# The last projection of a two-block transformer layer as seven block products with operand sums made on GpSimd

### Which function is being tuned?

```python
def second_block(x, ...):
    for l in range(DEPTH):
        ...
        y = jnp.concatenate([y_a, y_b, y_c, y_d], axis=-1).astype(dt)
        x = x + _rmsnorm(y @ w_out[l], norm_mix_post[l]).astype(dt)
        h = _rmsnorm(x, norm_ffn_pre[l]).astype(dt)
        gate, up = jnp.split(h @ ffn_w_up[l], 2, axis=-1)
        gate = _causal_dwconv(gate, ffn_conv_w[l], ffn_conv_b[l])
        f = jax.nn.gelu(gate, approximate=True) * up
        x = x + _rmsnorm(f @ ffn_w_down[l], norm_ffn_post[l]).astype(dt)
    return x
```

### Which lines change?

The last projection leaves `project_and_add` for a function of its own, `ffn_down`. The 1024 tokens, the 2816 rows of the weight and the 1024 columns are each cut in two, and the four output blocks are made from seven block products (1, 2, 5, 6, 7, 3, 4) in place of eight: 7 x 11 steps of 4 token tiles by 3 matmuls, 924 in all. Four of the products take sums of weight blocks, four take sums of blocks of f. `DownSums` makes the weight sums on GpSimd during the stage of `w_out` and writes them to DRAM; GpSimd makes the sums of f in place, inside `ffn_down`. Raw weights there have four buffers. `project_and_add` loses the branches that only the last projection used.

```diff
@@ project_and_add @@
-def project_and_add(K, tag, srcT, depth, weight, gain_row, x, y, src, out, squares=False, first=None, rows=None, head=None):
+def project_and_add(K, tag, srcT, depth, weight, gain_row, x, y, src, out, squares=False, aside=None):
...
+        if aside is not None:
+
+            @block.gpsimd
+            def _(pool):
+                aside.on_gpsimd(pool)
...
+class DownSums:
+
+    def __init__(self, K, scope, sums):
+        self.K, self.sums = K, sums
+        self.landed, self.stored = [K.sem(f"t_landed{b}") for b in range(2)], K.sem("t_stored")
+        self.raw, self.out = K.sb(scope, "t_raw", [P, 2, 2, D]), K.sb(scope, "t_out", [P, 4, HALF])
+
+    def on_gpsimd(self, pool):
+        K, tt, out = self.K, self.K.nc.gpsimd.tensor_tensor, self.out
+        weight = K.A["ffn_w_down_2"][0].rearrange("(h k p) n -> p h k n", h=2, p=P)
+        target = self.sums.rearrange("m (k p) n -> p k m n", p=P)
+
+        def load(k):
+            pool.dma_start(self.raw[:, k % 2], weight[:, :, k, :]).then_inc(self.landed[k % 2], 16)
+
+        load(0)
+        for k in range(FFT // 2):
+            if k + 1 < FFT // 2:
+                load(k + 1)
+            pool.wait_ge(self.landed[k % 2], 16 * (k // 2 + 1))
+            (b11, b12), (b21, b22) = ([self.raw[:, k % 2, h, c * HALF:(c + 1) * HALF] for c in range(2)] for h in range(2))
+            if k:
+                pool.wait_ge(self.stored, 16 * k)
+            tt(out[:, 0], b12, b11, ALU.subtract)
+            tt(out[:, 2], b22, b12, ALU.subtract)
+            pool.drain()
+            tt(out[:, 1], b22, out[:, 0], ALU.subtract)
+            pool.drain()
+            tt(out[:, 3], b21, out[:, 1], ALU.subtract)
+            pool.drain()
+            pool.dma_start(target[:, k], out[:]).then_inc(self.stored, 16)
+        pool.wait_ge(self.stored, 16 * (FFT // 2))
+
+def ffn_down(K, f, head, rows, first, sums, y, src, out):
+
+    nc, A = K.nc, K.A
+    weight, gain_row = A["ffn_w_down_2"][0], A["norm_ffn_post_2"]
+    DEPTH, SLOTS, H = FFT // 2, 4, NT // 2
+    PRODUCTS = (1, 2, 5, 6, 7, 3, 4)
+    steps = [(i, k) for i in range(7) for k in range(DEPTH)]
+    LAST = len(steps) - 1
+    landed, row_landed = ([K.sem(f"fd_{n}{b}") for b in range(SLOTS)] for n in ("landed", "row_landed"))
+    x_landed = [K.sem(f"fd_x_landed{h}") for h in range(2)]
+    gain_landed, stored = K.sem("fd_gain_landed"), K.sem("fd_stored")
+    formed, rounded, split, chunked, ended, copied, c11_kept, u_made, v_made, c22_made, c12_made, c21_made, gained, squared, meaned, rooted, added = (
+        K.sem(f"fd_{n}") for n in ("formed", "rounded", "split", "chunked", "ended", "copied", "c11_kept", "u_made", "v_made", "c22_made",
+                                   "c12_made", "c21_made", "gained", "squared", "meaned", "rooted", "added"))
+    with ExitStack() as scope, nc.Block() as block:
+        w = K.sb(scope, "fd_w", [P, SLOTS, HALF])
+        w_hi, w_lo, s_hi, s_lo = (K.sb(scope, f"fd_{n}", [P, SLOTS, HALF], F32R) for n in ("w_hi", "w_lo", "s_hi", "s_lo"))
+        gain = K.sb(scope, "fd_gain", [P, D])
+        junk = K.sb(scope, "fd_junk", [P, HALF])
+        ss = K.sb(scope, "fd_ss", [P, 2, NT])
+        rstd = K.sb(scope, "fd_rstd", [P, NT])
+        left, right = slice(0, HALF), slice(HALF, D)
+
+        def block_of(depth, tokens, k):
+            c = depth * DEPTH + k
+            return (head if c < 2 else f)[:, c, tokens * HALF:(tokens + 1) * HALF]
+
+        def operand(i, k):
+            depth, tokens = {1: (0, 0), 2: (1, 0), 5: (0, 1), 6: (0, 0), 7: (0, 1), 3: (1, 0), 4: (1, 1)}[PRODUCTS[i]]
+            return block_of(depth, tokens, k)
+
+        def raw(n):
+            return first[:, n, :] if n < 2 else w[:, n % SLOTS, :]
+
+        def weight_rows(i, k):
+            m = PRODUCTS[i]
+            low, high = slice(k * P, (k + 1) * P), slice((DEPTH + k) * P, (DEPTH + k + 1) * P)
+            return {1: weight[low, left], 2: weight[high, left], 3: weight[high, right]}[m] if m <= 3 else sums[{5: 0, 6: 1, 7: 2, 4: 3}[m], low, :]
+
+        def bank(i, t):
+            return K.ps[:, (H if PRODUCTS[i] in (5, 3) else 0) + t, :]
+
+        def x_tile(t):
+            at = 2 + 2 * (t % H)
+            return f[:, at:at + 2, right if t < H else left]
+
+        def wait_end(eng, i, t):
+            if t == H - 1 and i < 6:
+                eng.wait_ge(chunked, DEPTH * (i + 1))
+            else:
+                eng.wait_ge(ended, (H - 1) * i + t + 1)
+
+        @block.sync
+        def _(sp):
+            def load(n):
+                i, k = steps[n]
+                if n >= SLOTS + 2:
+                    sp.wait_ge(split, 2 * (n - SLOTS) + 1)
+                sp.dma_start(w[:, n % SLOTS, :], weight_rows(i, k)).then_inc(landed[n % SLOTS], 16)
+
+            def load_rows(c):
+                before = (c - 2) // SLOTS
+                if before:
+                    sp.wait_ge(row_landed[c % SLOTS], 16 * before)
+                sp.dma_start(f[:, c, :], rows[c * P:(c + 1) * P, :]).then_inc(row_landed[c % SLOTS], 16)
+
+            def load_x(h):
+                for t in range(h * H, (h + 1) * H):
+                    sp.dma_start(x_tile(t), src[t * P:(t + 1) * P, :].rearrange("p (h n) -> p h n", h=2)).then_inc(x_landed[h], 16)
+
+            for n in range(2, 6):
+                load_rows(n)
+                load(n)
+            for n in range(6, LAST + 1):
+                load(n)
+                if n < FFT:
+                    load_rows(n)
+                if n == FFT:
+                    sp.dma_start(gain[:], gain_row.to_broadcast([P, D])).then_inc(gain_landed, 16)
+                if n == 5 * DEPTH + SLOTS + 1:
+                    sp.wait_ge(split, 2 * 5 * DEPTH)
+                    load_x(0)
+            sp.wait_ge(formed, 4 * DEPTH)
+            sp.wait_ge(split, 2 * 4 * DEPTH)
+            load_x(1)
+            for t in range(NT):
+                sp.wait_ge(added, t + 1)
+                sp.dma_start(out[t * P:(t + 1) * P, :].rearrange("p (h n) -> p h n", h=2), x_tile(t)).then_inc(stored, 16)
+            sp.wait_ge(stored, 16 * NT)
+
+        @block.tensor
+        def _(pe):
+            mm = nc.tensor.matmul
+
+            def product(n, t, opens, closes):
+                i, b, tokens = steps[n][0], n % SLOTS, slice(t * P, (t + 1) * P)
+                mm(bank(i, t), s_hi[:, b, tokens], w_hi[:, b, :], start=opens, stop=False, skip_group_check=True)
+                mm(bank(i, t), s_hi[:, b, tokens], w_lo[:, b, :], start=False, stop=False, skip_group_check=True)
+                return mm(bank(i, t), s_lo[:, b, tokens], w_hi[:, b, :], start=False, stop=closes, skip_group_check=True)
+
+            for n in range(LAST + 1 - SLOTS):
+                i, k = steps[n]
+                m = PRODUCTS[i]
+                pe.wait_ge(split, 2 * n + 2)
+                for t in range(H):
+                    if k == 0 and m != 1 and m != 5:
+                        taken = {2: copied, 6: c11_kept, 7: u_made, 3: v_made, 4: c22_made}[m]
+                        pe.wait_ge(taken, t + 1)
+                    done = product(n, t, k == 0 and m in (1, 5, 6, 7), k == DEPTH - 1)
+                    if t == H - 1:
+                        done.then_inc(chunked, 1)
+                    elif k == DEPTH - 1:
+                        done.then_inc(ended, 1)
+            pe.wait_ge(split, 2 * LAST + 2)
+            for t in range(H):
+                for n in range(LAST + 1 - SLOTS, LAST + 1):
+                    done = product(n, t, False, n == LAST)
+                done.then_inc(ended, 1)
+
+        @block.scalar
+        def _(act):
+            def fill(n):
+                i, k = steps[n]
+                b = n % SLOTS
+                if n >= SLOTS:
+                    act.wait_ge(chunked, n - SLOTS + 1)
+                if n >= 2:
+                    act.wait_ge(landed[b], 16 * ((n - 2) // SLOTS + 1))
+                nc.scalar.activation(w_hi[:, b, :], raw(n), ACT.Copy).then_inc(rounded, 1)
+                if 2 <= n < FFT:
+                    act.wait_ge(row_landed[n % SLOTS], 16 * ((n - 2) // SLOTS + 1))
+                if 2 <= i <= 5:
+                    act.wait_ge(formed, n - 2 * DEPTH + 1)
+                nc.scalar.activation(s_hi[:, b, :], operand(i, k), ACT.Copy).then_inc(rounded, 1)
+
+            def square(c, t, values):
+                nc.scalar.activation(junk[:], values, ACT.Square, accum_out=ss[:, c, t:t + 1])
+                act.drain()
+                act.sem_inc(squared, 1)
+
+            def root(t, n=1):
+                act.wait_ge(meaned, 1 if t < H else t - H + 2)
+                nc.scalar.activation(rstd[:, t:t + n], rstd[:, t:t + n], ACT.Sqrt).then_inc(rooted, 1)
+
+            for n in range(LAST + 1):
+                fill(n)
+                if n == DEPTH - 1 + SLOTS - 1:
+                    for t in range(H):
+                        wait_end(act, 0, t)
```

(152 more changed lines are left out.)

### Where does the old version spend its time?

How to read it: one execution, slowest core, us unless ns; L and a number is a source line. 1 busy time by engine, 2 the same in 40 slices (tenths; PEclk the granted TensorE clock), 3 DMA queues, 4 the chain that set the end, 5 groups by cost and what they waited for, 6 DMA issues and landing times. The chain is left out here.

```text
span 3124.1 us, 42344 instructions
## 1 busy us (share of the span) xinstructions
PE 2770.0 (89%) x14382; PEld 2306.4 (74%) x14382; DVE 2019.5 (65%) x2489; ACT 1377.1 (44%) x2158; POOL 529.9 (17%) x342
## 2 busy tenths in 40 slices
PE   5999996799789999995899979667977799999998
PEld 5887785687768888884777768556855688887886
DVE  3996417674479999996652357664346888885344
ACT  4122327622268888885423125563335333332233
POOL 1233120020012111121222100001001443430000
PEclk9999998999889999998999989788688999999999
DMA  3112226043199999996413220302022122223322
GB/s 104 34 47 75 81 71 219 20 149 110 60 365 417 412 417 412 416 415 239 139 44 85 56 79 2 108 29 40 16 98 98 48 81 81 82 82 98 141 97 95
DMA packets 253445, 442.34 MB, mean 142 GB/s; under 512 B 34221, under 2 KB 153044, under 8 KB 253300
## 3 DMA queue, kind: packets, MB, share of 16 engines
q1 hardware_dynamic: 223972, 370.61, 33.3%
q10 hardware_dynamic: 20480, 39.85, 3.5%
q0 software_dynamic: 8848, 29.96, 2.9%
HBM read 359.54 MB, written 80.81 MB: 141 GB/s over the span
## 5 line engine op out<-in xcount | busy, mean ns | idle before, releaser
L2213 DVE TENSOR_TENSOR e_w_lo<-e_ring,e_w_hi 128x1024 fp32r<-128x1024 f32 x384 | 447.0, 1221 | 47.4 <-ACT e_w_hi L2140 47.4
L2140 ACT CAST e_w_hi<-e_ring 128x1024 fp32r<-128x1024 f32 x384 | 377.2, 1048 | 35.4 <-PE banks L2073 28.5
L2071 PE MATMUL banks<-e_w_hi,e_xT_hi 128*128 128x512 f32 x512 | 203.2, 397 | 0.0
L2073 PE MATMUL banks<-e_w_hi,e_xT_lo 128*128 128x512 f32 x512 | 200.5, 392 | 0.0
L2072 PE MATMUL banks<-e_w_lo,e_xT_hi 128*128 128x512 f32 x512 | 200.1, 391 | 0.0
L956 DVE SCALAR_TENSOR_TENSOR conv<-x_first,vectors,conv 128x1024 f32<-128x1024 f32 x120 | 186.5, 1555 | 9.8 <-issue 0.9
L940 POOL TENSOR_TENSOR p_w_lo<-p_w,p_w_hi 128x1024 fp32r<-128x1024 f32 (+1 forms) x48 | 111.5, 2323 | 338.7 <-ACT p_w_hi L866 338.7
L2349 PE MATMUL banks<-fd_w_hi,fd_s_hi 128*128 128x512 f32 x352 | 139.1, 395 | 12.3 <-DVE fd_s_lo L2447 12.3
L2621 PE MATMUL banks<-u_sums,u_w_hi 128*128 128x512 f32 (+1 forms) x364 | 140.0, 385 | 10.8 <-DVE u_sums L2800 9.5
L804 PE MATMUL banks<-h_hi,p_w_hi 128*128 128x512 f32 x352 | 141.2, 401 | 1.3 <-POOL p_w_lo L940 1.3
L2622 PE MATMUL banks<-u_sums,u_w_hi 128*128 128x512 f32 (+1 forms) x364 | 139.7, 384 | 0.0
(11 more groups left out here) (631 smaller groups left out, 7380.1 us busy)
## 6 DMA issues: line engine op xcount, KB each, us to landing
e_ring<-in_w_gate_e_dram SPq DMA_DIRECT2D x128, 512.0 KB, 6.4
e_ring<-in_w_up_e_dram SPq DMA_DIRECT2D x128, 512.0 KB, 7.0
e_ring<-in_w_down_e_dram SPq DMA_DIRECT2D x128, 512.0 KB, 5.5
u_w<-in_ffn_w_up_dram SPq DMA_DIRECT2D x44, 512.0 KB, 5.8
expert_results<-nothing SPq DMA_DIRECT2D x1, 16384.0 KB
expert_results<-e_y ACTq DMA_DIRECT2D x32, 512.0 KB, 7.7
p_w<-in_w_in_dram SPq DMA_DIRECT2D x24, 512.0 KB, 3.8
fd_w<-in_ffn_w_down_dram SPq DMA_DIRECT2D x42, 256.0 KB, 2.6
```

Source lines behind the costliest of these rows:

```text
L2071: mm(bank, xT_hi[:, b, k, :], w_hi[:, part, cols], start=(k == 0), stop=False)
L2073: last = mm(bank, xT_lo[:, b, k, :], w_hi[:, part, cols], start=False, stop=(k == KT - 1))
L2140: nc.scalar.copy(w_hi[:, part, :], experts.ring[:, slot, :]).then_inc(w_rounded, 1)
L2213: tt(w_lo[:, part, :], experts.ring[:, slot, :], w_hi[:, part, :].bitcast(F32), ALU.subtract).then_inc(w_split, 1)
```

### How long did it take before?

| what | us |
|---|---|
| median of 3 runs | 3133.83 |
| lowest and highest | 3132.35, 3134.49 |
| the profiled execution: its own time | 3125.92 |
| its span in the trace | 3124.1 |
| TensorE busy in the span | 2770.0 (89%) |
| VectorE busy | 2019.5 (65%) |
| ScalarE busy | 1377.1 (44%) |
| GpSimd busy | 529.9 (17%) |

### What happened to the run time?

The kernel now needs 0.61% more time.

| | before | changed |
|---|---|---|
| median, us | 3133.83 (5 runs, 3129.07 to 3134.77) | 3149.76 (5 runs, 3144.72 to 3160.48) |
| ratio to before | | 1.0061 (95% interval 1.0045 to 1.0078) |
| span of the profiled execution, us | 3124.1 | 3145.7 |

The change makes the kernel 0.6% slower; the medians are 15.9 us apart. Here are the lines of the changed kernel's page on busy time, on TensorE and DMA in 40 slices of the span (the projection by w_out begins in slice 30) and on the matmuls of the last projection, 924 in place of 1056; the last line is GpSimd's loads among the DMA issues.

A forecast was written before the change was run, and what follows sets the result against it. The prediction took TensorE to limit the last projection and GpSimd's eleven rounds to hold the barrier after w_out. 3134 us plus 30 us there, less 15 us net gain, gave 3149 us, between 3126 and 3180 us.

The forecast's parts named there:

- The gain of the last projection: Last projection: 30 us from fewer matmuls, less 5 us of stalls and 10 us at the end, net about 15 us.
- 132 fewer matmuls are worth 30 us: Last projection: TensorE is the limit at 0.225 us per matmul; dropping 132 of 1056 saves about 30 us.
- 5 us of stalls: Last projection, while GpSimd forms sums of f: VectorE subtractions slow to up to 1.76 us, charged 5 us.
- 10 us more behind the last matmul: End of last projection: VectorE's chain over four tiles trails the last matmul by some 10 us more than before.
- 4.5 us per tile: End of last projection: addition, square, root, gain and final operation on VectorE, against 2.7 us of TensorE per tile.
- 30 us more in the projection by w_out: Stage of w_out: eleven GpSimd rounds with the first load take about 142 us against 113 us, delaying the barrier.
- A round was put at 12.5 us: Weight sums beside w_out: four sums with drains, some 6.5 us, then a 1 MB store at 6 us with issue.
- The store must land before the next round: Weight sums beside w_out: the single buffer makes each round wait for its 1 MB store, 6 us with issue.

### Why was the prediction right, and where three of its terms were not?

The prediction said 3149 us, slower, because GpSimd's eleven rounds of weight sums, put beside the projection by w_out, outlast it and hold the barrier that every engine must pass. The measured median is 3149.8 us, against 3133.8 us before. **The main cause is shown**: with the weight sums left out the kernel took 3101.1 us, 0.9919 of the kernel before (0.9900 to 0.9938), and the stage of w_out had its old length of 112.8 us, where it has 156.8 us with them. That the total came within 1 us is luck. The gain of the last projection was put 9 us too low and the cost in the stage of w_out 14 us too low, so they nearly cancel; and the two traces lie 21.6 us apart, not 15 us.

- *132 fewer matmuls are worth 30 us.* Right. From the first to the last matmul the last projection took 220 us in place of 250 us. TensorE's recorded waits for VectorE in that stretch were 4.9 us, 7.0 us before.
- *5 us of stalls, since VectorE's subtractions run slower beside GpSimd.* The slowing is shown, and its size too, but it did not lessen the gain. In the changed kernel VectorE's subtractions of 512 columns take 0.92 and 0.89 us on average in the last projection, 0.69 us when GpSimd's sums of f are left out, and the trace from first matmul to end is then 5.5 us shorter. Against that, TensorE's wait before the last group of chunks shrank by 5.0 us: from 7.0 us, with a load of 2.51 us in its chain, to 2.0 us. The prediction had no term for it, and the two about cancel. That the four buffers for raw weights and the smaller steps shortened the wait is likely and was not tested. The Trainium skill says on its page "SBUF — State Buffer" (section "SBUF: two separate sides") that VectorE, reading two operands from SBUF, and a GpSimd operation that reads SBUF lock each other out for whole instructions. The trace agrees: single VectorE operations of 512 columns took 0.68 us or about 1.77 us, the longer one being the shorter plus most of a GpSimd operation of 1.28 us.
- *10 us more behind the last matmul.* Mis-sized: 6.0 us more. The estimate was 4.5 us per tile in VectorE's last chain; the four tiles came 3.79 us apart (3127.16, 3130.95, 3134.74 and 3138.53 us). The 10 us did not follow from its own terms either: four tiles at 4.5 us against 2.7 us of TensorE are 7.2 us. That the end hangs on this chain was right: with the sums of f left out the first to last matmul took 213.1 us in place of 220.2 us, yet from VectorE's last subtraction to the end it was 25.2 us in both. With the stall charge that makes the net gain of the last projection 24 us, not 15 us.
- *30 us more in the projection by w_out.* Mis-sized most: 44.3 us. A round was put at 12.5 us and took 13.6 us: the wait for the store with the two issues took the estimated 6 us (6.1 us), but the four sums with their drains took 7.4 us, not 6.5 us. The first load needed 8.7 us, with the first weights and the second load in flight beside it. From the last round's first sum to the barrier it was 11.1 us. What the prediction left out altogether is that the projection itself runs slower beside the transfers: its own 256 KB weight loads landed in 6.2 us in place of 2.6 us and its last operation came 12.6 us later. Had the rounds been short enough for the barrier, that part would have remained. With only the transfers beside it, the projection was 12.6 us longer; with only the subtractions, 4.5 us. The largest single piece is the chunk of weights loaded right behind the 4 MB of x: ScalarE waited for it 16.0 us in place of 6.6 us, and TensorE behind it 11.6 us in place of 0.9 us.
- *The store must land before the next round.* Right for this kernel, where it costs 4.6 us a round, but it is not the only thing that ties a round to the transfers. With a second buffer the round fell only to 12.9 us: the drain that the kernel puts between two subtractions, of which the second reads what the first wrote, stood until the load and store in flight were over. With semaphores in place of the drains as well, the round took 9.2 us, the barrier waited no longer, and the kernel was level with the kernel before (0.9997, 0.9984 to 1.0010).

A rule of the Trainium skill bears on the transfers. Its page "DMA: Bandwidth & Descriptors" (section "Anatomy of one DMA — SWDGE (gpsimd) path") gives 2.0 us plus the bytes over 436,000 per us, an estimate of 4.4 us for 1 MB. The trace has more: a median of 5.3 us for a store, and 9.4 us for a load issued right behind one.

What stays open: why the projection itself grew by 19.8 us with the second buffer and by 17.6 us with semaphores as well, more than beside the transfers alone. TensorE's waits for VectorE in that stage were 18.6 us before the change, 28.4 us in the changed kernel, 28.8 us with the transfers alone, 21.2 us with the subtractions alone, 30.5 us with the second buffer and 34.6 us with semaphores as well. How the rest divides, between slower VectorE operations and the granted TensorE clock (0.94 before and 0.88 in the changed kernel between 2290 and 2395 us), was not separated.

### What carries over to other kernels?

Work put on an idle engine beside another stage is free only if it ends before that stage's barrier and if its transfers find room: take the stage's length first (here 112.5 us), divide it by the number of rounds (eleven, so 10.2 us each), and compare that with one whole round, with its load, its sums, its store and every wait between. An idle engine says nothing of idle DMA: at 239 GB/s in place of 110 GB/s over the same stretch, the stage's own small loads took more than twice as long, and the one queued behind its largest load cost most. Where an engine both computes and issues its transfers, order its own instructions by semaphores: here that took a round from 12.9 us to 9.2 us.

### What did the runs show of the hardware?

- A drain on GpSimd waited for transfers that GpSimd itself had issued. With two store buffers, and so with a load and a store in flight, the idle time at it was 4.1 to 10.8 us in nine rounds; with only a store in flight it ended 4.8 us after the store's issue; with no transfer the same drain cost 0.15 us; with semaphores in its place the idle time was gone. Double buffering alone was therefore worth only 9 us of the stage.
- The same code up to the projection by w_out reached it between 2277.6 and 2297.5 us in eight profiled executions, a spread as large as the effect under study. So lengths of stages, not places in the span, are what two of these traces can be compared by.
